# The dots of the sample tokens in the peer_v stage: half rows on VectorE, or whole rows on GpSimd and ScalarE

**Profiler page.** The page is one execution under the profiler, slowest core; times in us unless marked ns, Lnnn a source line. Parts: engine busy times, 40 slices in busy tenths (PEclk is TensorE's granted clock), DMA queues, the critical chain, the costliest instruction groups (busy, mean ns, idle before and its releaser), DMA issues. The chain is left out here.

```text
span 2283.0 us, 24585 instructions
## 1 busy us (share of the span) xinstructions
PE 1582.1 (69%) x8027; PEld 1308.3 (57%) x8027; DVE 1822.5 (80%) x2819; ACT 871.0 (38%) x1500; POOL 834.8 (37%) x593
## 2 busy tenths in 40 slices
PE   8999999888978000000222223799999999999897
PEld 6777777668978000000121122677778777777796
DVE  4587873476665999998899985699999999998566
ACT  3200003212345122122777782444444444444443
POOL 0000000000000688887777776743444444442000
PEclk9999999778988555555555556999999999999898
DMA  7234433344543999999999993399999999998263
GB/s 207 82 111 147 140 118 127 100 148 146 162 112 108 411 422 419 409 422 393 397 420 404 421 422 165 121 364 370 371 368 377 361 368 361 376 367 288 87 166 97
DMA packets 238876, 619.56 MB, mean 271 GB/s; under 512 B 26388, under 2 KB 172436, under 8 KB 180628
## 3 DMA queue, kind: packets, MB, share of 16 engines
q0 software_dynamic: 56320, 369.13, 39.9%
q1 hardware_dynamic: 182484, 249.61, 32.8%
HBM read 606.56 MB, written 12.13 MB: 271 GB/s over the span
## 5 line engine op out<-in xcount | busy, mean ns | idle before, releaser
L1452 ACT CAST v_high<-ring 128x1024 fp32r<-128x1024 f32 x256 | 268.8, 1053 | 332.2 <-DMA ring<-in_peer_v 190.5
L1615 DVE TENSOR_TENSOR v_low<-ring,v_high 128x1024 fp32r<-128x1024 f32 x256 | 309.7, 1222 | 23.3 <-ACT v_high L1452 19.2
L264 PE MATMUL ps<-low,ring 128*128 128x288 f32 x1280 | 313.6, 408 | 4.4 <-DMA ring<-in_w_in 3.4
L1298 PE MATMUL ps<-v_high,act_h 128*128 128x512 f32 x896 | 293.7, 397 | 5.4 <-ACT v_high L1452 5.0
L1298 PE MATMUL ps<-v_high,act_l 128*128 128x512 f32 x896 | 292.3, 396 | 0.0
L264 PEld LDWEIGHTS ps<-low,ring 128*128 128x128 f32 x1280 | 244.3, 191 | 72.6 <-issue 5.0
L1154 POOL DMA_INDIRECT ring<-in_peer_u,work x128 | 124.4, 972 | 428.2 <-DVE work L1519 372.3
L1273 PE MATMUL ps<-work 128*128 128x128 f32 x512 | 105.0, 369 | 233.9 <-ACT work L1402 213.2
L1281 PE MATMUL ps<-ident,work 128*128 128x128 f32 x6 | 1.8, 440 | 377.4 <-DVE work L1537 377.4
L1303 PE MATMUL ps<-v_low,act_h 128*128 128x512 f32 x896 | 253.5, 399 | 3.5 <-DVE v_low L1615 3.4
L1473 DVE CUSTOM_DVE_ANT_0 ring<-ring,ps 128x2048 f32<-128x2048 f32 x100 | 227.2, 2277 | 23.3 <-DMA ring<-in_peer_u,work 22.7
(11 more groups left out here) (415 smaller groups left out, 3653.8 us busy)
## 6 DMA issues: line engine op xcount, KB each, us to landing
ring<-in_peer_v SPq DMA_DIRECT2D x128, 1024.0 KB, 7.9
ring<-in_w_in SPq DMA_DIRECT2D x20, 2048.0 KB, 8.3
ring<-in_w_out SPq DMA_DIRECT2D x16, 1024.0 KB, 5.8
ring<-in_w_ple_gate SPq DMA_DIRECT2D x16, 1024.0 KB, 5.8
out<-work SPq DMA_DIRECT2D x37, 256.0 KB, 3.1
work<-in_state_mlstm_C SPq DMA_DIRECT2D x32, 256.0 KB, 4.6
ring<-in_peer_w_q SPq DMA_DIRECT2D x8, 1024.0 KB, 5.4
ring<-in_w_glu SPq DMA_DIRECT2D x4, 1024.0 KB, 5.2
```

What stands on the lines that cost most here:

```text
L264: m = pe.matmul(ps[2 * s + c][:, 0:T], ring[:, s, k * WB + c * P:k * WB + (c + 1) * P], rhs[:, k, :], start=(k == 0), stop=(k == kt - 1))
L1298: pe.matmul(ps[4 * i + 2 * hf + c], a, vh[:, hf, 512 * c:512 * c + 512], start=first and a is a_h, stop=False)
L1452: o.do(act.copy(vh[:, hf, :], vn[b % 3][:, 1024 * hf:1024 * hf + 1024]), sem("vh_done"))
L1615: o.do(v.tensor_tensor(vl[b % 3][:, hf, :], vn[b % 3][:, 1024 * hf:1024 * hf + 1024], vh[:, hf, :].bitcast(F32), ALU.subtract), sem("vl_do ...
```

**Timings so far.**

| what | value |
|---|---|
| time, median of 3 runs | 2280.6 us (2280.35 to 2282.43) |
| the profiled execution | 2284.85 us, its span 2283.0 us |
| busy TensorE, VectorE, ScalarE, GpSimd | 1582.1, 1822.5, 871.0, 834.8 us |
| the peer_v stage (first and last matmul) | about 1460 to 2103 us of the span |
| ScalarE cast of a half block, VectorE subtraction of it | 1053 ns, 1222 ns |
| VectorE half dot of a sample row (L1581) | 1218 ns |
| GpSimd gather of a late row (L1193), three buffers | 1635, 1651, 1579 ns |

**Task.**

```python
ub = jnp.take(U, ib, axis=0)
act = jax.nn.gelu(jnp.einsum('thkd,td->thk', ub, xb).astype(f32)) * gb
vb = jnp.take(V, ib, axis=0)
return jnp.einsum('thk,thkd->td', act.astype(V.dtype), vb).astype(c.dtype)
```

**Modification.** The dot of sample row j becomes one product over the whole row on GpSimd, in its loop at block 2j, and one copy with an accumulated sum on ScalarE, at block 2j+2 after the gates of the next block. The gathers of the rows of `U` move to the odd blocks: row b//2+1 at block b. The two half dots on VectorE, and the addition of their two results, are gone.

```diff
--- before.py
+++ after.py
@@ -1114,10 +1114,8 @@
         vb = [low[:, KD * T + 2 * D:KD * T + 2 * D + DG], wk(O_OH + 2048, 1, DG)[:, 0, :]]
         vb.append(alias("late_row", sb_at["rstd"], DG, dt=F32))
         vacc = wk(X + NI, 1, DG)[:, 0, :]
-        val2 = wk(X + NI + DG, 1, TS)[:, 0, :]
         HC = D // 2
         ADD0 = PK // 2 + 3
-        dot_half = {1 + n: [(n // 2, n % 2)] for n in range(2 * TS)}
         add_half = {}
         for n in range(2 * TS):
             add_half.setdefault(ADD0 + n * (PK - ADD0) // (2 * TS), []).append((n // 2, n % 2))
@@ -1202,6 +1200,10 @@
                                         bass.IndirectOffsetOnAxis(ap=idx[:, NG + n % NS_:NG + n % NS_ + 1], axis=0)).then_inc(
                     sem(f"s_in{n % 2}"), 16)
 
+            def sample_product(j):
+                pool.wait_ge(sem(f"s_in{j % 2}"), 16 * (j // 2 + 1))
+                pool.tensor_tensor(srow[j % 2], srow[j % 2], cS, ALU.mult).then_inc(sem("prod_ready"), 1)
+
             pool.wait_ge(sem("idx_ready"), 10)
             sample_rows(0)
             late_rows(0)
@@ -1211,10 +1213,13 @@
             for b in range(PK):
                 if b + 3 < P:
                     late_rows(b + 3)
-                for base, plan in ((2, dot_half), (NS_ + 2, add_half)):
-                    for j, half in plan.get(b, ()):
-                        if half and base + j < 2 * NS_:
-                            sample_rows(base + j)
+                if b % 2 == 0 and b // 2 < NS_:
+                    sample_product(b // 2)
+                if b % 2 == 1 and 0 < b // 2 <= NS_:
+                    sample_rows(b // 2 + 1)
+                for j, half in add_half.get(b, ()):
+                    if half and NS_ + 2 + j < 2 * NS_:
+                        sample_rows(NS_ + 2 + j)
 
         def pe_peer(pe):
             pe.wait_ge(sem("key_in"), 16)
@@ -1442,7 +1447,7 @@
             gates_high(0)
             for b in range(PK):
                 if b == ADD0 - 1:
-                    act.wait_ge(sem("s_dots"), 1)
+                    o.settle()
                     o.do(act.activation(val[:, COLS[2]], val[:, COLS[2]], ACT.Gelu_apprx_tanh), sem("act_gates"))
                 for hf in range(2):
                     if hf == 0:
@@ -1452,6 +1457,10 @@
                     o.do(act.copy(vh[:, hf, :], vn[b % 3][:, 1024 * hf:1024 * hf + 1024]), sem("vh_done"))
                 if b + 1 < PK:
                     gates_high(b + 1)
+                if b % 2 == 0 and 0 < b // 2 <= NS_:
+                    j = b // 2 - 1
+                    act.wait_ge(sem("prod_ready"), by_pool[NG] + j + 1)
+                    o.do(act.activation(srow[j % 2], srow[j % 2], ACT.Copy, accum_out=val[:, NG + j:NG + j + 1]), sem("s_used"))
             act.wait_ge(sem("v_done"), 2 * PK)
             for c in range(4):
                 o.do(act.copy(otok[:, 0, 512 * c:512 * c + 512], ps[c]), sem("o_copied0"))
@@ -1572,15 +1581,6 @@
                                          ALU.is_equal, ALU.mult), sem("oh_dve") if j else None)
 
 
-            def sample_dot(j, half):
-                cs = slice(HC * half, HC * half + HC)
-                if half == 0:
-                    v.wait_ge(sem(f"s_in{j % 2}"), 16 * (j // 2 + 1))
-                row = srow[j % 2][:, cs]
-                to = val2[:, j:j + 1] if half == 0 else val[:, NG + j:NG + j + 1]
-                o.do(v.tensor_tensor_reduce(row, row, cS[:, cs], 1.0, 0.0, ALU.mult, ALU.add, to),
-                     sem("s_used") if half else None)
-
             def sample_add(j, half):
                 cs = slice(HC * half, HC * half + HC)
                 if half == 0:
@@ -1617,11 +1617,6 @@
                 if b + 1 < PK:
                     gates_low(b + 1)
                 late_add(b)
-                for j, half in dot_half.get(b, ()):
-                    sample_dot(j, half)
-                if b == 2 * NS_:
-                    o.settle()
-                    o.do(v.tensor_tensor(val[:, COLS[2]], val[:, COLS[2]], val2, ALU.add), sem("s_dots"))
                 if b == ADD0 - 1:
                     gated(2)
                 for j, half in add_half.get(b, ()):
```

**Forecast.** TensorE set the pace at 9.8 us for two blocks; the GpSimd chain through the row landing would make it 13.5, so 30 periods pay 3.7 us, 111 us: 2390 us, range 2335 to 2450, slower at 0.92.

**Outcome.** New time over old: 1.0618, so slower.

The changed kernel takes 2426.43 us (median of 6 runs, 2414.52 to 2436.70) against 2281.25 us before (6 runs, 2280.29 to 2283.57). The ratio is 1.0618, with a 95% interval of 1.0596 to 1.0639: 145 us more. The forecast was 2390 us, 2335 to 2450, slower.

The account below looks back on a forecast made before the run.

Parts of the forecast that it names:

- the chain through the landing: peer_v stage, GpSimd: product, late-row gather, gaps and landing run in series, 13.5 us for two blocks instead of 9.8, costing 111 us.
- late-row gather: On GpSimd between product j and the request for row j+1: put at 1.6 us of each period.
- the estimate of 7 us between 5.8 and 9.4: Landing of the next row in peer_v: about 7 us; 5.8 would give a 75 us loss, 9.4 a 180 us loss.
- the product costs VectorE nothing: Row product in peer_v: counted as 4.5 us of GpSimd per two blocks, with no slowing of VectorE counted.
- VectorE's relief: Two half dots leave VectorE every second block, about 2.5 us, off the path; at most a few microseconds of stalls saved.
- gaps: Small pauses in GpSimd's chain of product, late-row gather and landing: put at 0.4 us a period.
- strongest way to no loss: Row lands within about 3.3 us of issue, products stay ahead of ScalarE, VectorE's relief removes some stalls: 2273 us.
- ScalarE had room: ScalarE in peer_v, busy 49.4 us of 100: 1.9 us more per 9.8 us fits between two casts if the product is there.

**Why the kernel became slower, and where the prediction was right or wrong.**

**The main cause.** The row product on GpSimd brings two waits with it. The first: GpSimd asks for the next sample row only behind the product, and the next product waits for that row to land, so two blocks take 14.45 us where TensorE alone needs 9.8. The second: while the product runs, VectorE's operations with two inputs in SBUF stand still, and TensorE waits for their results. Either would have cost most of the 145 us, and they overlap. With the row asked for a block earlier, so that no product waited for a landing, the kernel took 2410.16 us, 125 us above before. With the product replaced by a fill that reads nothing, and the rows still asked for late, it took 2388.5 us, 103 us above. With both edits it took 2295.11 us, 10 us above. The changed kernel took 2426.43 us.

The table sets beside the medians what the profiled execution of each kernel shows of the stage, from its first matmul to its last, in us: TensorE's idle time ahead of the matmuls of the high part (mostly for ScalarE's cast) and of the low part (for VectorE's subtraction), and what its 2688 matmuls took.

| | median above before | length of the stage | idle, high part | idle, low part | matmuls |
|---|---|---|---|---|---|
| kernel before | 0 | 642.3 | 5.4 | 3.5 | 839.5 |
| changed kernel | 145 | 782.1 | 51.3 | 49.9 | 886.3 |
| rows early, product | 125 | 771.7 | 3.0 | 88.3 | 887.3 |
| rows late, fill | 103 | 745.5 | 71.7 | 2.6 | 877.5 |
| rows early, fill | 10 | 648.0 | 12.3 | 2.6 | 839.5 |

In each row the growth of the last three columns makes up the growth of the stage to within 1 us. In the changed kernel the first wait sets the pace, since each of 30 products waited for its row; the second enters by making that chain longer.

**Right: the chain through the landing.** The prediction said that the gather of row j+1, placed behind product j on GpSimd and one block ahead of product j+1, makes a chain: product, late-row gather, landing, product. It put a landing at 7 us, the period at 13.5 us and the loss at 111 us. The run with this wait alone had a period of 13.4 us and lost 103 us. In the changed kernel GpSimd stood idle 136 us for landings, 7.1 us in the mean from the start of a gather to its product (7.8 with the fills), so the estimate of 7 us between 5.8 and 9.4 was good.

**Wrong: the product costs VectorE nothing.** The prediction counted the product as GpSimd time only (4.5 us, measured 4.77 in the mean), put its effect on VectorE at nothing without a reason, and took VectorE's relief, 2.5 us a pair of blocks, at face value. In fact the product stops VectorE: each of the twelve products that start from 1579 to 1739 us in the changed kernel is met by a VectorE operation with two inputs in SBUF, and that operation ends 0.3 to 1.1 us behind the product, after 4.2 to 5.5 us in place of 0.4 to 1.2. In the run with early rows the subtraction averaged 1741 ns over the kernel against 1222: 256 x 0.519 = 133 us of blocking. The engine that was to be relieved of 2.5 us a product is blocked for about 4.2.

This is most of what the changed kernel has above the forecast. Its period was 14.45 us where 13.5 was said, which makes 28 of the 36 us between forecast and time. In the means of the 30 periods the terms are: product 4.77 us (said: 4.5), late-row gather 1.55 (1.6), landing 7.14 (7), gaps 1.0 (0.4). Of the gaps 0.6 are GpSimd waiting for a late addition that VectorE finished late. The product was also held up itself: three that began just behind a subtraction took 5.3 to 5.6 us.

So the right number holds some luck. A second wait worth 125 us by itself was missing from the sum, and the time came out within the range only because the two overlap.

**Also wrong: what would avoid the loss.** The prediction's strongest way to no loss was a row that lands within 3.3 us of its issue, for 2273 us. With the rows asked for a block earlier no product waited for a landing, and the kernel still took 2410.16 us.

**Right: ScalarE had room.** The 1.9 us sum was said to fit between casts if the product is there. With neither wait present the kernel lost 10 us, not over 100.

**Not forecast: the clock.** The granted clock was 1.00 in this stretch before and 0.87 after. It reads 0.50 for about 3 us behind most pauses of TensorE, and the matmuls of the stage take 38 to 48 us longer in the three slow kernels. In the run with early rows, where TensorE is on the path, this is over a third of the loss. It comes with the pauses and is not a cause by itself: without them it read 1.00 again, and the matmuls took 839.5 us as before.

**It could have been read in the trace before.** There a part of the prompt's dots is taken by the same GpSimd product, and VectorE's own dots run beside it undisturbed (all 135 of them from 850 to 1300 us took 2.26 to 2.29 us); but those have their second operand in PSUM. A tiny VectorE operation with two SBUF inputs in the same stage (timeline of the kernel before) does not escape:

```profile
906.92 4.50 POOL L1174 TENSOR_TENSOR ring<-ring,work 128x2048 f32<-128x2048 f32 x1 [0.45 <-DMA ring<-in_peer_u,work]
...
907.98 3.48 DVE L1519 SCALAR_TENSOR_TENSOR work<-work 128x32 uint32<-128x32 f32 x1
```

It has 32 elements a partition, takes 0.19 us at its shortest, and here 3.48: it ends at 911.46, the product at 911.42. Two more of its six instances from 850 to 1300 us meet a product early and take 3.5 us.

The Trainium skill, page "SBUF — State Buffer", section "Who interferes with whom", states this as a rule: a VectorE instruction with two SBUF inputs contends with a GpSimd instruction that reads SBUF, not with one that only writes it, and the contention is an exclusive lock. By that rule the product blocks the subtraction and the fill doesn't, and these runs agree: 4.2 to 5.5 us beside the product, at most 1.30 us beside the fills.

**What to carry to other kernels.**

Before work moves from VectorE to GpSimd, ask what VectorE does meanwhile: two-input operations in SBUF stand still for a GpSimd product, and if a consumer takes their results in small steps with one buffer ahead, a blocked step goes through to it. An in-order engine that both asks for a transfer and waits for it should ask for the next one before it starts on the present one. And where two waits run side by side, taking away one shows little (145 us became 125): take away each, and both, before weighing either.

**What the runs showed that was not expected.**

- A GpSimd product of 128x2048 float32 blocks a VectorE two-input operation to its end (an operation of 0.75 us took 4.97), while GpSimd fills of the same tile left it at 1223 ns in the mean.
- A pause of TensorE of some 2.2 us was followed by a granted clock of 0.50, and six matmuls that took 2.34 us for 1.4; with such pauses every 13.8 us the mean clock from 1650 to 1850 us was 0.89.
- A 128x2048 float32 fill on GpSimd took 1.81 us, the product with a second tensor 4.6.
- The gather of a late row kept GpSimd busy for 1.6 us in the kernel before and for about 1.0 us beside the less busy VectorE of the run with late rows and fills; why is open.
